# A hybrid attention and mLSTM layer on eight cores: another order ahead of the first u projection

## The chip, the cores and the metric

The kernel runs on the 8 cores of one Trainium2 chip, all with the same program on their own share of the tokens. The metric is the device time in microseconds of the slowest core, taken over one launch. All data is float32; wide products are split into a high part (fp32r) and a remainder, and multiplied in two or three passes.

## The reference

One layer of a diffusion backbone on 512 latent tokens and 256 context tokens, model width 2048. What matters here:

```python
mod = silu(c) @ w_ada + b_ada            # six rows of 2048: shift, scale, gate, twice
h = x * (1 + mod[1]) + mod[0]            # the same for the context tokens
z = h @ w_in                             # q(512) | kv(256) | k_rope(64) | u(1024) | v | o | gates(16)
c_q = rms_norm(z_q) * g_q;  c_kv = rms_norm(z_kv) * g_kv     # x * rsqrt(mean(x^2) + 1e-6)
u = silu(dwconv3(z_u) + b);  gates = cumulative log-sigmoids and running maxima of z_gates + b_gate
y = concat(attention(c_q, c_kv, rope), mlstm(u, v, o, gates)) @ w_out
x = LN(alpha * x + mod[2] * y)
f = (silu(dwconv3(gate)) * up) @ w_down;  x = LN(alpha * x + mod[5] * f)
```

## The kernel before

The program has no tile framework. Each engine has one hand-written instruction stream, and semaphores tie them together. Its stages in order:

1. To about 157 us: the first two rows of `mod` come from 32 parts of `w_ada` of 1 MB each (`wada`, loaded by SP, line 495, in eight groups of four, multiplied in line 1535), and eight "early" units give the columns of k_rope, gates, kv and the first chunk of u.
2. 157 to 441 us: a list of 56 units, `UNITS`. A unit is one 512 KB tile of weights in one of three buffers (`raw`, fetched by SP in line 489), which TensorE works through in the order of the list. A unit is either *split* ("u", half a chunk of 128 columns for all tokens; 48 matmuls in lines 1560 and 1561) or *whole* ("q", "o", "nope", "rope", "uk", for the core's own 66 tokens). Units 9 to 15 are the last early unit and six of q, 16 is u(1,0), 17 o(0,0), 18 u(1,1), 19 and 20 o, 21 u(2,0), 23 u(2,1), 26 u(3,0). A split unit needs a copy by ScalarE (`w_hi`, line 731) and a remainder by VectorE (`w_lo`, line 1049); `SPLIT_AHEAD` says at which earlier unit both engines make them (at 13 for unit 16, at 16 for 18, at 18 for 21, at 23 for 26).
3. Beside stage 2, VectorE multiplies the six later parts of `w_ada` itself: 96 tiles of 512 KB (`dve_w`, five buffers, fetched by POOL in line 648 as buffers come free; one instruction of line 1143 for each). `DVE_ADA` hands so many tiles to each unit. Every 16 tiles make one accumulator (`dve_acc`, two of them by turns), which TensorE sums over partitions (`sum_dve`, line 1636) after unit `SUM_AT[i]`, and VectorE keeps as a row (`keep_mod_row`, line 1176).
4. Also beside it: the gate chain. ScalarE takes Abs, Exp, Ln of the gate rows (lines 824 to 826, the semaphore `soft_ready`), VectorE then runs `gate_step` 0 to 7 (scans and maxima, lines 1100 to 1126, the semaphore `gates_ready`), three steps per unit. The steps start at unit 14.
5. 441 to 624 us: attention, the mLSTM weights, and the value sums, for which 16 tiles of `w_v` (`wv`, two buffers) and 16 of `xnat` are loaded.
6. From 624 us: the output projection and the MLP, whose 148 tiles of 1 MB stream through the `ring`, nine and later ten buffers of 8 KB per partition at the offsets in `SLOTS`. `fetch_stream(n)` waits for whoever used that memory before. Four are fetched beside `wv` at the steps in `STREAM_BESIDE`.

What sets the order around the change: at the 512-token root of kv, ScalarE waits for sums on TensorE, takes Sqrt (line 786), and VectorE a reciprocal of 768 columns (line 1152) and the two products (line 1155); this stands on VectorE at unit 16 behind the remainder of unit 18. The q root is a second Sqrt (line 803) and a small reciprocal (line 1208). SP's queue and POOL's are first in, first out; each fetch waits in its turn.

## Time and profile before

| | us |
|---|---|
| median of 3 runs (slowest core) | 1102.58 (1100.63 to 1103.93) |
| the profiled execution's own time | 1107.65 |
| its span (core 2, the slowest) | 1106.1 |
| spans of the other cores | 1083.9 to 1101.7 |
| TensorE busy in the span | 910.1 (82%) |
| VectorE / ScalarE / POOL busy | 610.7 / 377.1 / 208.4 |
| DMA | 315.74 MB, mean 285 GB/s |

The time of the profiled execution lies 1.55 us above its span. A line of the trace tells when an instruction began, how long it ran, and, in brackets, how long its engine had been idle before it and whose event ended that idle time. The stages of the table of windows carry the mean clock granted to TensorE and the share of time in which the 16 DMA engines were busy.

### The profile page before, as it was taken

The page shows a single profiled execution, that of the slowest core. Times are in us where ns is not written, and L with a number is a line of the kernel's source. Part 1 is how long each engine was busy: PE and PEld are TensorE (multiplying, and loading weights), DVE is VectorE, ACT ScalarE, POOL GpSimd, SP SyncE. Part 2 cuts the span into 40 slices and gives each one's busy share as a digit, 9 for nine tenths or more (in the row PEclk, how much of TensorE's full clock was granted, in tenths as well). Part 3 has the DMA queues.
Part 4 walks back from the last instruction along what each step waited for, and adds up shares of the span by engine and source line. Part 5 has one row for each costly group of instructions (what it writes and reads, how often), then busy time and mean ns, then how long its engine had stood idle before and what let it go on. Part 6 is the DMA issues. An engine that isn't in the chain of part 4 may idle for free.

```text
span 1106.1 us, 12605 instructions; the slowest of 8 cores (1083.9 to 1106.1 us)
## 1 busy us (share of the span) xinstructions
PE 910.1 (82%) x4292; PEld 569.5 (51%) x4292; DVE 610.7 (55%) x612; ACT 377.1 (34%) x401; POOL 208.4 (19%) x213
## 2 busy tenths in 40 slices
PE   3498995877999897879998897989799888876665
PEld 0265571654656876356587554655455555521211
DVE  0223235886457673576764686877987887500003
ACT  0222222431211211222232463677567766400000
POOL 0000011022112220021000000035855544410000
PEclk9898999888888788988899998899999999999998
DMA  8999969399799999677359899699999999999993
GB/s 271 327 330 330 334 213 313 97 299 311 232 289 303 307 286 294 222 223 232 115 168 295 258 321 321 224 335 346 339 332 341 323 334 345 336 337 344 339 339 115
DMA packets 60430, 315.74 MB, mean 285 GB/s; under 512 B 7225, under 2 KB 7873, under 8 KB 36031
## 3 DMA queue, kind: packets, MB, share of 16 engines
q1 hardware_dynamic: 41935, 247.81, 67.8%
q0 software_dynamic: 18432, 67.12, 19.5%
q8 instruction: 36, 0.59, 0.2%
q14 instruction: 27, 0.22, 0.1%
HBM read 314.28 MB, written 0.57 MB: 285 GB/s over the span
## 4 chain that ended last, share of the span: by engine, by line
PE 48%; DMA 27%; DVE 11%; issue 5%; ACT 4%; POOL 2%; SPq 1%; DVEq 0%; POOLq 0%; ACTq 0%
PE ps L1907 15%; DMA ring<-stream 12%; DMA wada<-ada 7%; DMA raw<-z_w 5%; DVE ring_lo L1378 4%; PE ps L1561 4%; PE ps L1526 3%; PE ps L1535 2%; ACT s_hi L946 2%; PE ps L1891 2%; DVE dve_acc L1143 2%; PE ps L1524 2%; PE ps L1560 2%; PE ps L1579 2%; DMA dve_w<-ada 2%
## 5 line engine op out<-in xcount | busy, mean ns | idle before, releaser
L1378 DVE TENSOR_TENSOR ring_lo<-ring,s_hi 128x2048 fp32r<-128x2048 f32 (+1 forms) x107 | 251.1, 2372 | 60.3 <-ACT s_hi L946 60.2
L946 ACT ACTIVATE s_hi<-ring 128x2048 fp32r<-128x2048 f32 (+1 forms) x107 | 197.7, 1862 | 74.6 <-PE ps L1907 62.9
L1907 PE MATMUL ps<-s_hi,x_st 128*128 128x512 f32 (+1 forms) x352 | 142.6, 411 | 31.4 <-DVE ring_lo L1378 31.2
L1907 PE MATMUL ps<-ring_lo,x_st 128*64 128x512 f32 (+1 forms) x352 | 137.4, 400 | 0.0
L1143 DVE SCALAR_TENSOR_TENSOR dve_acc<-dve_w,cT_s,dve_acc 128x1024 f32<-128x1024 f32 x90 | 115.2, 1280 | 28.5 <-DMA dve_w<-ada 23.9
L648 POOL DMA_DIRECT2D dve_w<-ada x96 | 51.4, 536 | 363.6 <-DVE dve_acc L1143 202.5
L2011 PE MATMUL ps<-ring,h_all 128*64 128x512 f32 x352 | 84.3, 601 | 38.3 <-DMA ring<-stream 37.2
L1049 DVE TENSOR_TENSOR w_lo<-raw,w_hi 128x1024 fp32r<-128x1024 f32 x22 | 26.9, 1224 | 156.1 <-ACT w_hi L731 156.1
L1907 PEld LDWEIGHTS ps<-s_hi,x_st 128*128 128x128 f32 (+1 forms) x352 | 58.2, 165 | 77.9 <-issue 50.9
L666 POOL TENSOR_TENSOR conv<-gT,vecs 128x256 f32<-128x256 f32 x11 | 24.4, 2215 | 282.5 <-ACT gT L993 282.5
L1424 DVE TENSOR_TENSOR down_sb<-ps,gate 128x512 f32<-128x512 f32 x2 | 1.4, 692 | 131.6 <-PE ps L2011 131.6
L2011 PEld LDWEIGHTS ps<-ring,h_all 128*64 128x64 f32 x352 | 24.8, 136 | 95.6 <-issue 95.4
L1535 PE MATMUL ps<-wada,cpad 128*32 128x512 f32 x256 | 41.8, 731 | 38.7 <-DMA wada<-ada 38.7
L731 ACT ACTIVATE w_hi<-raw 128x1024 fp32r<-128x1024 f32 x22 | 23.2, 1056 | 146.8 <-DMA raw<-z_w 146.8
L1907 PE MATMUL ps<-s_hi,x_lo 128*66 128x512 f32 x176 | 71.0, 404 | 0.0
L1907 PEld LDWEIGHTS ps<-ring_lo,x_st 128*64 128x64 f32 (+1 forms) x352 | 48.6, 138 | 24.7 <-issue 1.8
L1579 PE MATMUL ps<-raw,h_own 128*66 128x512 f32 x96 | 49.9, 656 | 8.1 <-DMA raw<-z_w 7.1
L1560 PE MATMUL ps<-hT_hi,w_hi 128*128 128x256 f32 x112 | 37.6, 335 | 16.4 <-DVE w_lo L1049 16.4
L1561 PE MATMUL ps<-hT_hi,w_hi 128*128 128x512 f32 x112 | 49.2, 440 | 0.0
L1561 PE MATMUL ps<-hT_lo,w_hi 128*128 128x512 f32 x112 | 49.2, 439 | 0.0
L1561 PE MATMUL ps<-hT_hi,w_lo 128*128 128x512 f32 x112 | 49.0, 437 | 0.0
L1143 DVE SCALAR_TENSOR_TENSOR dve_acc<-late_w,cT_s,dve_acc 128x1024 f32<-128x1024 f32 x30 | 38.4, 1281 | 7.3 <-DMA late_w<-ada 5.6
(281 smaller groups left out, 1622.6 us busy)
## 6 DMA issues: line engine op xcount, KB each, us to landing
ring<-stream SPq DMA_DIRECT2D x148, 1024.0 KB, 14.9
dve_w<-ada POOLq DMA_DIRECT2D x96, 512.0 KB, 7.9
wada<-ada SPq DMA_DIRECT2D x32, 1024.0 KB, 15.4
raw<-z_w SPq DMA_DIRECT2D x56, 512.0 KB, 7.9
late_w<-ada POOLq DMA_DIRECT2D x32, 512.0 KB, 5.5
wv<-w_v SPq DMA_DIRECT2D x16, 512.0 KB, 5.3
xT_s<-xT SPq DMA_DIRECT2D x4, 1536.0 KB, 18.3
xnat_s<-xnat SPq DMA_DIRECT2D x16, 384.0 KB, 8.7
```

The lines of the kernel that those rows point to most:

```text
L648: pool.dma_start(dve_w[m % ADA_SLOTS][:], io["ada25"][i, k]).then_inc(dve_w_in[m % ADA_SLOTS], 16)
L946: nc.scalar.activation(s_hi[:, n % HI, cols], ring[SLOT_OF[n]][:, cols], ACT.Copy).then_inc(s_hi_ready, 1)
L1049: nc.vector.tensor_tensor(w_lo[:, s % 2, :], raw[:, n % RAWS, :], w_hi[:, s % 2, :].bitcast(F32), ALU.subtract).then_inc(lo_ready, 1)
L1143: nc.vector.scalar_tensor_tensor(acc[:], w[:], cT[:, k:k + 1], acc[:], ALU.mult, ALU.add)\
L1378: nc.vector.tensor_tensor(ring_lo[SLOT_OF[n]][:, cols], ring[SLOT_OF[n]][:, cols], s_hi[:, n % HI, cols].bitcast(F32), ALU.subtract).then_ ...
L1526: mm = nc.tensor.matmul(ps[:, 2 * p + i, :], lhs, hh[:, kt, CTX:TOK], start=first, stop=last)
L1535: mm = nc.tensor.matmul(ps[32 * k:32 * k + 32, 6, :], cpad[:, 4 * s + k, :], wada[:, s, k, :], start=(s == 0), stop=(s == 3))
L1560: nc.tensor.matmul(ps[:, 2 + x, 0:CTX], lhs, hh[:, kt, 0:CTX], start=first, stop=last)
L1561: mm = nc.tensor.matmul(ps[:, x, :], lhs, hh[:, kt, CTX:TOK], start=first, stop=last)
L1579: mm = nc.tensor.matmul(ps[0:NT, bank, :], h_own[:, flat(kt, NT)], raw[:, n % RAWS, e * 512:(e + 1) * 512], start=(kt == 0), stop=(kt == K ...
L1907: mm = nc.tensor.matmul(dst[0:rows, :], lhs, w[:, cols], start=first and p == 0, stop=last and p == len(stationary) - 1)
L2011: mm = nc.tensor.matmul(ps[r * OWN:(r + 1) * OWN, c, :], h_all[:, f, :], ring[SLOT_OF[n]][:, cols], start=(f == 0), stop=(f == FC - 1))
```

## The change

- **Gate chain.** ScalarE's Abs, Exp, Ln stand at unit 12 in place of 13, ahead of the copy for unit 16; VectorE's steps start at unit 13 in place of 14. At unit 13 VectorE does its tiles and steps 0 to 2, and makes the remainder for unit 16 only at unit 14.
- **Roots.** rsqrt becomes exp(-0.5 ln(x)) on ScalarE for both roots; both reciprocals on VectorE go. ScalarE's kv root moves ahead of the copy for unit 18, VectorE's kv product ahead of the remainder for unit 18. The silu of the first chunk of u moves to unit 21.
- **Scratch.** `kr_tmp` and `rms_kv` no longer lie on the second accumulator (offset 172), so its first tile waits for an early event (`h_lo_ready`) and not for the kv product; two waits on `normed` go.
- **Tiles.** Units 10 to 14 get two tiles of `dve_w` each in place of one. After unit 16, 77 tiles are spread in place of 82. By unit 20, 25 tiles are done in place of 21; by unit 26, 42 in place of 38; by unit 47, 87 in both.
- **Sums.** `SUM_AT` goes from 21, 25, 32, 40, 46 to 20, 26, 33, 40, 48; the rows are kept a unit later. The transposes of q move ahead of the second sum of `o`. The first row is sent out behind fetch 32 in place of 30.
- **wada and POOL.** The parts use the four buffers in reverse, so that `dve_w` tiles 1 and 2 may be fetched after 29 parts in place of 32.
- **Ring.** Slots 3 to 8 get other offsets and waits; tile 3 is fetched ahead of `xnat`, tile 4 where tile 3 was, and three tiles beside `wv` (at steps 6, 8, 10) in place of four (7, 9, 11, 13).

```diff
-_first = {EARLY1: 5, EARLY1 + 1: 1, EARLY1 + 2: 1, EARLY1 + 3: 1, EARLY1 + 4: 1, EARLY1 + 5: 1, EARLY1 + 6: 1, U1: 3}
+_first = {EARLY1: 5, EARLY1 + 1: 2, EARLY1 + 2: 2, EARLY1 + 3: 2, EARLY1 + 4: 2, EARLY1 + 5: 2, EARLY1 + 6: 1, U1: 3}
...
-Q_TURNED_BY = UNITS.index(("o", 1, 0)) + 1
-SUM_AT = [max(ada_done_after(i) + 1, Q_TURNED_BY) for i in range(IN_STREAM - 1)]
+Q_TURNED_BY = UNITS.index(("o", 0, 1)) + 1
+SUM_AT = [max(ada_done_after(i) + 3, Q_TURNED_BY) for i in range(IN_STREAM - 1)]
...
-SLOTS = [4, 12, 20, 124, 84, 140, 164, 92, 152, 36]
+SLOTS = [4, 12, 20, 152, 124, 140, 92, 84, 164, 36]
...
-STREAM_BESIDE = [7, 9, 11, 13]
+STREAM_BESIDE = [6, 8, 10]
...
-    kr_tmp = at("kr_tmp", [ROPE, LAT], 172)
+    kr_tmp = at("kr_tmp", [ROPE, LAT], 189.5)
...
-    rms_kv = at("rms_kv", [P, TOK], 172)
+    rms_kv = at("rms_kv", [P, TOK], 199)
...
-                    sp.dma_start(wada[:, s], io["ada01"][j, s].rearrange("p (k m) -> p k m", m=512)).then_inc(ada_in[s], 16)
+                    sp.dma_start(wada[:, 3 - s], io["ada01"][j, s].rearrange("p (k m) -> p k m", m=512)).then_inc(ada_in[s], 16)
...
-                if n == min(ada_done_after(1) + 6, NU - 1):
+                if n == min(ada_done_after(1) + 9, NU - 1):
                     send_row(0)
                     fetch_row(2)
...
                 elif n == 3:
+                    sp.wait_ge(dve_ada_done, IN_STREAM * KT)
+                elif n == 4:
                     sp.wait_ge(q_done, 1)
                     sp.wait_ge(k_done, 1)
-                elif n == 4:
+                elif n == 7:
                     sp.wait_ge(y_done, 2)
-                elif n == 6:
+                elif n == 8:
                     sp.wait_ge(w_turned, ML_HEADS)
-                elif n == 7:
-                    sp.wait_ge(y_lo_ready, 2)
-                elif n == 8:
-                    sp.wait_ge(dve_ada_done, IN_STREAM * KT)
...
             sp.dma_start(mask[:], io["mask"]).then_inc(mask_in, 16)
+            fetch_stream(3)
             for k in range(XN):
                 fetch_xnat(k)
...
-            fetch_stream(3)
+            fetch_stream(4)
...
                 if m == 1:
-                    pool.wait_ge(ada_used, 32)
+                    pool.wait_ge(ada_used, 29)
...
-                if c == 1:
-                    act.wait_ge(normed, 2)
-                elif c == 2:
+                if c == 2:
...
             for n in range(EARLY1, NU):
+                if n == U1:
+
+                    act.wait_ge(sum_ready, 1)
+                    own_chain.after(nc.scalar.activation(rms_kv[:], ps[:, 4:6, :].rearrange("p a b -> p (a b)")[:, 0:TOK],
+                                                         ACT.Ln, bias=eps[:], scale=1.0 / KV_LORA))
+                    nc.scalar.activation(rms_kv[:], rms_kv[:], ACT.Exp, scale=-0.5).then_inc(root_ready, 1)
                 if n in SPLIT_AHEAD:
                     hi_part(SPLIT_AHEAD[n])
...
-                if n == EARLY1 + 4:
+                if n == EARLY1 + 3:
 
                     act.wait_ge(biased, 1)
...
                     elif i == 1:
-                        dve.wait_ge(normed, 2)
+                        dve.wait_ge(h_lo_ready, KT)
...
                 elif n == U1:
-                    dve.wait_ge(root_ready, 1)
-                    nc.vector.reciprocal(stat[0:NT, 42:43], stat[0:NT, 41:42]).then_inc(normed, 1)
+                    norm_kv()
+                    lo_part(SPLIT_AHEAD[n])
+                elif n == EARLY1 + 4:
+                    add_tiles(tiles)
+                    tiles = []
                 elif n in SPLIT_AHEAD:
                     add_tiles(tiles[:2])
                     tiles = tiles[2:]
-                if n in SPLIT_AHEAD:
                     lo_part(SPLIT_AHEAD[n])
-                if n == U1:
-                    norm(1, zkv, KVK, V_GKV, rms_kv, TOK)
+                elif n == EARLY1 + 5:
+                    lo_part(SPLIT_AHEAD[EARLY1 + 4])
                 add_tiles(tiles)
...
-                if n > EARLY1 + 4:
-                    while step < min(8, 3 * (n - EARLY1 - 4)):
+                if n > EARLY1 + 3:
+                    while step < min(8, 3 * (n - EARLY1 - 3)):
...
-                elif (kind, c, half) == ("o", 0, 1):
+                elif (kind, c, half) == ("u", 1, 1):
                     pe.wait_ge(narrow_kept, Q_NAT)
                     turn_own(7)
```

## Rows read from the trace of the kernel before

**Rows 1.** Spans of all cores: core, span in us, mean granted TensorE clock.

```profile
core 2: 1106.1 us, clock 0.919
...
core 7: 1083.9 us, clock 0.945
```

**Rows 2.** Stages, core 2: stage, length, busy by engine, clock, DMA share, GB/s.

```profile
190.00:225.00 35.00, 26.57 (x112) 19.68 (x112) 27.62 (x26) 14.80 (x15) 2.65 (x5) 0.85 0.39 127
225.00:283.00 58.00, 44.51 (x196) 29.77 (x196) 44.14 (x45) 12.35 (x17) 14.31 (x27) 0.86 0.98 308
283.00:441.00 158.00, 141.40 (x717) 110.76 (x715) 92.99 (x102) 26.96 (x39) 28.62 (x54) 0.81 0.91 285
719.00:960.00 241.00, 211.37 (x952) 132.19 (x951) 193.49 (x79) 167.08 (x129) 132.90 (x72) 0.99 0.99 337
```

**Rows 3.** TensorE in order of time: start us, us, line, operation, idle before.

```profile
146.24 1.07 PE L1535 MATMUL ps<-wada,cpad 128*32 128x512 f32 x8
...
193.97 0.55 PE L1560 MATMUL ps<-hT_hi,w_hi 128*128 128x256 f32 x1 [4.39 <-DVE w_lo L1049]
...
211.38 0.36 PE L1560 MATMUL ps<-hT_hi,w_hi 128*128 128x256 f32 x1 [3.41 <-DVE w_lo L1049]
...
230.93 0.55 PE L1560 MATMUL ps<-hT_hi,w_hi 128*128 128x256 f32 x1 [5.62 <-DVE w_lo L1049]
...
243.16 1.88 PE L1636 MATMUL ps<-dve_acc,pick_s 128*4 128x512 f32 x4
...
267.01 3.57 PE L1636 MATMUL ps<-dve_acc,pick_s 128*4 128x512 f32 x4 [7.87 <-DVE dve_acc L1143]
```

**Rows 4.** VectorE in order of time, 160 to 230 us, same columns.

```profile
169.78 1.28 DVE L1143 SCALAR_TENSOR_TENSOR dve_acc<-dve_w,cT_s,dve_acc 128x1024 f32<-128x1024 f32 x1 [2.46 <-DMA dve_w<-ada]
...
179.05 1.13 DVE L1231 TENSOR_SCALAR gi<-gi,gbias 4x768 f32<-4x768 f32 x2
...
192.59 1.23 DVE L1049 TENSOR_TENSOR w_lo<-raw,w_hi 128x1024 fp32r<-128x1024 f32 x1 [10.16 <-ACT w_hi L731]
...
198.33 1.75 DVE L1100 SCALAR_TENSOR_TENSOR gf<-gf,soft 4x1536 f32<-4x1536 f32 x1 [3.32 <-ACT soft L826]
...
205.32 1.21 DVE L1108 TENSOR_TENSOR gi<-gi,soft 4x1024 f32<-4x1024 f32 x1
...
209.84 0.16 DVE L1208 RECIPROCAL stat<-stat 66x1 f32<-66x1 f32 x1 [0.17 <-DVE gf L1120]
...
211.16 4.95 DVE L1152 RECIPROCAL rms_kv<-rms_kv 128x768 f32<-128x768 f32 x1
216.21 1.95 DVE L1155 SCALAR_TENSOR_TENSOR zkv<-zkv,vecs,rms_kv 128x768 f32<-128x768 f32 x2
```

**Rows 5.** ScalarE in order of time, 190 to 230 us, same columns.

```profile
192.33 1.47 ACT L824 ACTIVATE soft<-gf 4x1536 f32<-4x1536 f32 x1
...
196.74 1.48 ACT L826 ACTIVATE soft<-soft 4x1536 f32<-4x1536 f32 x1
...
226.09 1.28 ACT L829 ACT_TABLE_LOAD   x1 [15.26 <-DVE gf L1126]
```

**Rows 6.** DMA queues, 170.3 to 180 us: kind, packets, MB, share of time.

```profile
q0 software_dynamic: 576, 2.09, 64.2%
q1 hardware_dynamic: 340, 1.18, 35.2%
```

**Rows 7.** DMA issues, 133 to 133.8 us: tile, queue, size, us to landing.

```profile
wada<-ada SPq DMA_DIRECT2D x1, 1024.0 KB, 12.5
```

**Rows 8.** The chain that ended last, 150 to 300 us: start, us, what.

```profile
247.40 10.69 DMA raw<-z_w
...
282.54 7.25 DMA mod_d<-mod_row
```

**Rows 9.** Waits, 441 to 625 us: who waited for whom, total us, times, longest.

```profile
PE ps L1891 <- DMA wv<-w_v: 6.0, 3, 2.6
```

More of the change, by code:

```diff
@@ L601, in _ @@
                 if k in STREAM_BESIDE:
-                    fetch_stream(4 + STREAM_BESIDE.index(k))
-            for n in range(4 + len(STREAM_BESIDE), NSLOT):
+                    fetch_stream(5 + STREAM_BESIDE.index(k))
+            for n in range(5 + len(STREAM_BESIDE), NSLOT):
                 fetch_stream(n)
@@ L772, in _ @@
                 kind, c, half = UNITS[n]
-                if kind == "u" and half == 0 and c:
+                if kind == "u" and half == 0 and c > 1:
+                    if c == 2:
+                        silu_u(0)
                     silu_u(c - 1)
@@ L782, in _ @@
                     nc.scalar.activation(sq_kv[1][:], zkv[:, 1, :], ACT.Square).then_inc(z_kept, 1)
-                elif n == U1:
-                    act.wait_ge(sum_ready, 1)
-                    nc.scalar.activation(rms_kv[:], ps[:, 4:6, :].rearrange("p a b -> p (a b)")[:, 0:TOK], ACT.Sqrt,
-                                         bias=eps[:], scale=1.0 / KV_LORA).then_inc(root_ready, 1)
                 if n == O_TURN[0] + 1:
@@ L802, in _ @@
                     own_chain.after(nc.scalar.activation(ps[0:NT, 7, :], ps[0:NT, 6, :], ACT.Square, accum_out=stat[0:NT, 40:41]))
-                    nc.scalar.activation(stat[0:NT, 41:42], stat[0:NT, 40:41], ACT.Sqrt, bias=eps[0:NT, :],
-                                         scale=1.0 / Q_LORA).then_inc(root_ready, 1)
+                    own_chain.after(nc.scalar.activation(stat[0:NT, 41:42], stat[0:NT, 40:41], ACT.Ln, bias=eps[0:NT, :],
+                                                         scale=1.0 / Q_LORA))
+                    own_chain.after(nc.scalar.activation(stat[0:NT, 42:43], stat[0:NT, 41:42], ACT.Exp, scale=-0.5))
                 elif (kind, c, half) == ("o", 0, 0):
                     act.wait_ge(normed, 1)
-                    act.wait_ge(sum_ready, 1)
                     nc.scalar.activation(z_nat[:], ps[0:NT, 6, :], ACT.Identity, scale=stat[0:NT, 42:43])\
                       .then_inc(narrow_kept, 1)
-                elif (kind, c, half) == ("o", 1, 0):
+                elif (kind, c, half) == ("o", 0, 1):
                     act.wait_ge(own_turned, 1)
@@ L1148, in add_ada_late, with norm_kv @@
                         len(range(1 + m % 4, IN_STREAM * KT, ADA_SLOTS)) + m // 4 + 1)
-            def norm(r, z, n, v, rms, width):
-                dve.wait_ge(root_ready, r + 1)
-                own_chain.after(nc.vector.reciprocal(rms[:], rms[:]))
-                for k in range(n):
-                    x = z[:, k, :] if width == TOK else z[:, flat(k, NT)]
-                    last = nc.vector.scalar_tensor_tensor(x, x, vec(v + k), rms[:], ALU.mult, ALU.mult)
+            def norm_kv():
+                dve.wait_ge(root_ready, 1)
+                for k in range(KVK):
+                    last = nc.vector.scalar_tensor_tensor(zkv[:, k, :], zkv[:, k, :], vec(V_GKV + k), rms_kv[:], ALU.mult,
+                                                          ALU.mult)
                 last.then_inc(normed, 1)
@@ L1259, in _ @@
                 for i in range(IN_STREAM - 1):
-                    if n == SUM_AT[i] + 1:
+                    if n == SUM_AT[i] + 2:
                         keep_mod_row(i)
@@ L1534, in _ @@
                     for k in range(4):
[L1535 removed]
+                        mm = nc.tensor.matmul(ps[32 * k:32 * k + 32, 6, :], cpad[:, 4 * s + k, :], wada[:, 3 - s, k, :],
                                               start=(s == 0), stop=(s == 3))
@@ L1574, in narrow_unit @@
                 elif m == 0:
-                    pe.wait_ge(root_ready, 2)
+                    pe.wait_ge(root_ready, 1)
                 raw_wait(n)
@@ L1593, in nope_unit @@
                 if c == 0:
-                    pe.wait_ge(normed, 2)
+                    pe.wait_ge(normed, 1)
                 for e in range(2):
@@ L1713, in _ @@
                     sum_dve(dve_after[n])
-            pe.wait_ge(normed, 2)
+            pe.wait_ge(normed, 1)
             pe.wait_ge(row_ready, IN_STREAM - 1)
```

3 lines of the change are left out of this document (1 added, 2 removed).

## The prediction

> **What bounds the kernel now.** I read the spans first: core 2 ends last, at 1106.1 us, with a mean clock of 0.919 against 0.945 on core 7 [rows 1]. Then the stages [rows 2]. From 719 us the DMA engines are busy 0.99 of the time at 337 GB/s: every later MB costs 3.1 us and waits for buffers that the output projection and MLP free. What comes before only sets when that stretch begins, so a microsecond won before 719 us should arrive at the end whole.
>
> The change works mostly at 157 to 283 us. There the DMA share is 0.39 from 190 to 225 and 0.98 from 225 to 283 [rows 2]: some 21 us (0.61 x 35) of idle DMA, and then a stretch that DMA fills. In order of time TensorE shows why [rows 3]: it starts u(1,0) at 193.97, u(1,1) at 211.38, u(2,0) at 230.93, each after an idle wait for VectorE's remainder (4.39, 3.41, 5.62 us), and at 267.01 a sum after 7.87 us of waiting for the last tile of its accumulator. VectorE [rows 4] has the gate steps from 198.33 to 209.67, a reciprocal of 4.95 us, the kv product of 1.95, and the last steps end only at 226, when ScalarE can go on [rows 5]. While VectorE does these it frees no tile buffer, and the DMA engines have nothing to do.
>
> **The change part by part.** Times are on core 2 of the profiled execution, 1107.65 us, which lies 5.07 above the median of 1102.58; I carry the difference over to the median.
>
> *POOL's first fetch.* Two `dve_w` tiles (1.05 MB) may be issued after part 29 (about 137.5 us, three parts of 3.3 us ahead of the end of part 32 at 147.3), while the last part, issued at 133.5, needs 12.5 us to land [rows 7], at 146.0, and is used at 146.24 [rows 3]. 1.05 MB at 338 GB/s (2.09 and 1.18 MB in 9.7 us, [rows 6]) is 3.1 us. So the cost is between 0 (all hidden) and 3.1 us. I take +1.0: core 2 has 0.2 us to spare, but the slack is a matter of the core. Nothing comes back, since tile 3 waits for the last h in either kernel.
>
> *Tiles of units 10 to 14.* Software (q0) transfers, the tiles, get 64% while q1, the unit weights, get 35% [rows 6]: 0.524 MB at 215 GB/s is 2.43 us a tile. Tile 4 is there at 169.78 [rows 4], so tile 7 lands at 177.1, 8 at 179.5, 10 at 184.4. VectorE then does tile 8 to 180.8, the key rotation (2.0 us), tiles 9 and 10 to 185.7, and the gate bias (two pairs of 1.13, now starting at 179.05 [rows 4]) to 188.0. This is 6.8 us later than the 181.2 now. It is the price of doing three more tiles, with their landing, ahead of the bias.
>
> *Gate chain.* ScalarE's chain takes 5.9 us from 192.33 to 198.22 [rows 5]. Now it stands behind the copy of unit 16; moved ahead it starts at 188.1 and ends at 194.0. On VectorE steps 0 to 2 (198.33 to 203.9, as 5.6 us) then end at 199.7, and the remainder for unit 16, now queued behind them, takes 1.23 us to 200.9. TensorE starts u(1,0) at 201.0 and not 193.97: **+7.0 us**. Queued behind the wait for `soft_ready` are that remainder on VectorE and, on ScalarE, the copy for unit 16 (its weights land near 191). VectorE goes on: two tiles (2.6) 203.5, steps 3 to 5 (4.35, from 205.32 to 209.67) 207.9, one tile 209.2, steps 6 and 7 (some 4.0: a scan of 1.3 and four short ones) 213.2, kv product (1.95) 215.1, remainder (1.23) 216.4. The 4.95 and 0.16 us of reciprocals are gone. TensorE starts u(1,1) at 216.5, **+5.1**.
>
> *Roots.* On ScalarE two Sqrt become two Ln and two Exp. The trace shows Exp and Ln back to back without a load between (the chain ends in Ln at 196.74) and table loads of 1.28 us [rows 5]; with Abs, Exp, Ln, Exp in one run, four of six loads between 190 and 240 us fall away, 5.1 us, and two calls of about 0.9 us come in. ScalarE is idle for over 15 us there (the wait at 226.09), so on the path this is worth nothing beside the reciprocals; without that cover it would still be a gain. The Trainium skill (ScalarE: Activation LUTs, What ACT_TABLE_LOAD costs) puts a switch at about 2.66 us, a drain included; by that the loads removed would be 10.6 us in place of 5.1. No sum here changes with it.
>
> *From unit 18 to 26.* Units 18 to 20 take 13.93 us (211.38 to 225.31), so unit 20 ends at 230.4. The first sum now comes next: between 1.8 and 3.6 us by the two sums shown (the first took 1.8 at the high clock level of 2.4 GHz, the other 3.57 near the lower of 1.2), taken 1.9. TensorE has just worked without a pause, so I take the first. The wait of 5.62 before u(2,0) goes, as the remainder for it can be ready at about 226. u(2,0) starts at 232.3. It and the column transposes took 12.2 us from 230.93 to 243.16, after an idle wait; without one I take 11.2, end 243.5. The kernel now stands at 245.04 there, its sum included: **-1.5**. Then o(1,1) frees the buffer for unit 26, whose weights were issued at 247.40 and took 10.69 us [rows 8]; now 245.5, landed 256.2, copy and remainder 2.7 us, u(3,0) at 258.9. TensorE's own work ends before, at 257.6 (14.1 us from 245.04 to 259.14). The kernel now starts u(3,0) at 270.58, after the wait of 7.87 and a sum of 3.57. With the sum moved behind u(3,0), 11.7 less 2.0 makes **-9.7**.
>
> Is there DMA time for it? By unit 26 the plan wants four more tiles (6.3 us at 338 GB/s), and it is to be done 9.7 us earlier: 16 us more of busy DMA, from the 21 us now idle. VectorE has 25 tiles done near 231 us where it now has 17 (to 16 at 229, one more beside), so the buffers are asked for earlier. It fits, with little over.
>
> *283 to 441 us.* The send of the first row holds SP for 7.25 us ahead of the weights of u(4,0) [rows 8]; behind fetch 32 it holds those of a whole unit that has slack. Two more sums stop waiting. Bounds 0 and -4; I take **-2**.
>
> *Clock.* Core 2 has 0.81 from 283 to 441 with TensorE busy 141.4 of 158 us, against 0.86 before [rows 2]. Denser work may bring the lower level earlier; bounds 0 and +4, taken **+2**.
>
> *Ring.* Tile 3 (3.1 us of DMA) goes out near 436 us beside late tiles and `xnat`: 0 to +3, taken **+0.5**. Beside `wv` one of four tiles is gone; TensorE waits there three times, 6.0 us in all [rows 9]. A quarter is **-1.5** (bounds -3 and 0). The ring is full by 700 us either way, so nothing else comes of it.
>
> Sum: +1.0 - 9.7 - 2 + 2 + 0.5 - 1.5 = -9.7. On the median 1102.6 - 9.7 = **1093**.
>
> **The rivals.**
> 1. *Tiles land slower.* If both kinds of queue share evenly, a tile takes 3.1 us and not 2.43; tile 10 lands at 188.4 and everything from the bias on is 4.0 us later, while the weights get more. The lead on DMA shrinks with it. 1102.6 - 5.7 = 1097. For it: the change asks for more tiles in just this stretch. Against: 64 to 35 in [rows 6]. The Trainium skill (DMA: Bandwidth & Descriptors, Queues, rings and completion order) has each engine go round the queues packet by packet, which speaks for an even share; the trace does not agree, with 64.2% against 35.2%. Chance 0.18.
> 2. *The sum's wait comes back as another.* If DMA, not the sum, ends u(3,0)'s wait (DMA is at 0.98 in that stretch), the weights of unit 26 land when they do now and the late start of u(1,0) eats the lead: 1102, no change. The change then doesn't do what it says. Chance 0.10.
> 3. *Slower, by the clock.* TensorE without its waits is granted the lower level more. The price is on view: core 2 is 22 us longer than core 7 at 0.919 against 0.945 [rows 1], about 0.85 us for 0.001. If the mean on the slow core falls by more than 0.012 (below 0.907), the 9.7 us are used up; at 0.904 the time is 1102.6 - 9.7 + 12.7 = 1105.6. It decides in 225 to 441 us. Against: long dense stretches now keep 0.99 (719 to 960). Chance 0.09.
> 4. *More than forecast.* The chain starts sooner because tiles 7 to 10 are already there (bias at 184, 4 us won), and waits between 283 and 441 us go as well: 1087. Chance 0.09.
>
> My forecast of 1093, from 1088 to 1098, has 0.54.
>
> **How the numbers follow.** A measurement tells 0.3% (3.3 us) from no change. Faster: forecast, rival 1 and rival 4, 0.81. Same: rival 2, 0.10. Slower: rival 3, 0.09. The range: bounds of the terms around 1093 reach down to 1085 (all favourable parts of the ring, the waits and no front cost) and up to 1100, which takes in rival 1 and leaves out 2 and 3.
>
> **What would show it.** Right: POOL's second fetch near 137.5 and TensorE's last part at 146 to 149; bias near 188; u(1,0) *later* than 193.97, at 199 to 202; no reciprocal of 4.95; the first sum ahead of u(2,0) without a wait; u(3,0) started at 256 to 262; DMA share over 0.6 from 190 to 225. Wrong: a DVE or DMA wait of over 5 us ahead of u(3,0); the share from 190 to 225 still near 0.4; a mean clock on the slowest core below 0.907; or wv waits as long as now.

## The result, and the profile after

The changed kernel takes 1091.62 us in the median of four executions, against 1101.61 for the kernel before on the same chip. The ratio is 0.9891, with an interval of 0.9859 to 0.9922: 12 us faster, where 1093 was forecast against 1102.58. In some executions of most kernels one die ran at a lower clock and took longer (here one of 1116.39 us, so that the medians lie 10 us apart where the ratio says 12); such executions are left out of all ratios and times compared below, and of the profile of v_cs, which is of this kind, only cores 0 to 3 are read. The profiled execution took 1090.06 us; the spans of its cores lie between these two:

```profile
core 3: 1088.5 us, clock 0.944
core 4: 1070.3 us, clock 0.951
```

Core 3 is the slowest here. I show core 2, since its rows answer to those shown of before, and give means over all eight cores where a difference is worked out. First the stages of core 2, which answer to [rows 2]. The columns are the stage, its length, busy time of TensorE, its weight loads, VectorE, ScalarE and POOL, the granted clock, the DMA share and GB/s:

```profile
190.00:225.00 35.00, 21.22 (x90) 16.70 (x89) 28.61 (x31) 12.24 (x15) 5.27 (x10) 0.76 0.65 218
225.00:283.00 58.00, 56.20 (x280) 38.24 (x278) 40.38 (x41) 14.50 (x21) 12.47 (x24) 1.00 0.98 314
283.00:441.00 158.00, 136.63 (x722) 99.29 (x722) 95.45 (x112) 29.62 (x46) 28.15 (x53) 0.96 0.94 307
719.00:960.00 241.00, 212.39 (x955) 127.37 (x955) 176.80 (x72) 151.48 (x120) 126.48 (x72) 0.98 1.00 339
```

From 190 to 225 us TensorE works *less* than before (21.22 us against 26.57) and the DMA engines more (0.65 against 0.39). That is the trade of the change. From 225 to 283 us TensorE works 56.20 us in place of 44.51. In the last stage TensorE and DMA do the same as before, with DMA at 1.00.

TensorE of core 2 in order of time, which answers to [rows 3]:

```profile
147.38 1.06 PE L1536 MATMUL ps<-wada,cpad 128*32 128x512 f32 x8
...
202.26 0.55 PE L1561 MATMUL ps<-hT_hi,w_hi 128*128 128x256 f32 x1 [11.33 <-DVE w_lo L1049]
...
217.52 0.35 PE L1561 MATMUL ps<-hT_hi,w_hi 128*128 128x256 f32 x1 [2.46 <-DVE w_lo L1049]
...
231.37 1.88 PE L1637 MATMUL ps<-dve_acc,pick_s 128*4 128x512 f32 x4
...
256.39 0.68 PE L1561 MATMUL ps<-hT_hi,w_hi 128*128 128x256 f32 x1
...
265.22 1.88 PE L1637 MATMUL ps<-dve_acc,pick_s 128*4 128x512 f32 x4
```

u(1,0) starts at 202.26 after a wait of 11.33 us, the longest to the end of the units. Neither sum (line 1637) waits here, and u(3,0) starts at 256.39 without a wait, where the kernel before had 270.58.

VectorE of core 2, which answers to [rows 4]:

```profile
185.55 1.28 DVE L1143 SCALAR_TENSOR_TENSOR dve_acc<-dve_w,cT_s,dve_acc 128x1024 f32<-128x1024 f32 x1 [2.13 <-DMA dve_w<-ada]
186.75 1.13 DVE L1232 TENSOR_SCALAR gi<-gi,gbias 4x768 f32<-4x768 f32 x2
...
195.10 1.75 DVE L1100 SCALAR_TENSOR_TENSOR gf<-gf,soft 4x1536 f32<-4x1536 f32 x1 [3.58 <-ACT soft L826]
...
200.89 1.23 DVE L1049 TENSOR_TENSOR w_lo<-raw,w_hi 128x1024 fp32r<-128x1024 f32 x1 [0.24 <-DVE soft L1105]
...
214.31 1.93 DVE L1153 SCALAR_TENSOR_TENSOR zkv<-zkv,vecs,rms_kv 128x768 f32<-128x768 f32 x2
```

The price of the front is legible in four steps: a wait for the last tile ahead of the bias, the bias, the wait for ScalarE's chain, and the gate steps, all ahead of the remainder that TensorE waits for. ScalarE of core 2, which answers to [rows 5]:

```profile
189.09 1.48 ACT L824 ACTIVATE soft<-gf 4x1536 f32<-4x1536 f32 x1 [16.44 <-DVE gf L1232]
190.64 1.28 ACT L825 ACT_TABLE_LOAD   x1
191.94 1.48 ACT L825 ACTIVATE soft<-soft 4x1536 f32<-4x1536 f32 x1
...
197.37 0.90 ACT L770 ACTIVATE rms_kv<-ps,eps 128x768 f32<-128x768 f32 x1
198.37 0.84 ACT L772 ACTIVATE rms_kv<-rms_kv 128x768 f32<-128x768 f32 x1
```

Between the end of the Abs (190.57) and the start of the Exp (191.94) lie 1.37 us, 1.28 of them the table load. The Trainium skill (ScalarE: Activation LUTs, What ACT_TABLE_LOAD costs) gives about 2.66 us for a switch, half of it a drain; here the whole gap was 1.37 us, and the measurement decides. The root pair costs 1.74 us and is done long before VectorE comes to the product at 214.31.

The DMA queues of core 2 from 170.3 to 180 us, which answer to [rows 6] (packets, MB, share of time):

```profile
q0 software_dynamic: 524, 1.91, 68.9%
q1 hardware_dynamic: 266, 0.94, 32.1%
```

The tiles still get the larger share. But in the stage from 283 us there is a second change, which the prediction priced at 4 us at most. SP's queue of core 2, where the first row is sent (line 517), its bias fetched (line 513), and the weights are fetched (line 489):

```profile
270.76 1.11 SPq L489 DMA_DIRECT2D raw<-z_w  x2
277.79 0.27 SPq L517 DMA_DIRECT2D mod_d<-mod_row  x1
283.75 0.27 SPq L513 DMA_DIRECT2D mod_row<-bias  x1
284.11 13.90 SPq L489 DMA_DIRECT2D raw<-z_w  x5
```

SP stands still from 272 to 284 us, yet the DMA engines are full in the next 17 us. Here is that stretch, after:

```profile
283.00:300.00 17.00, 16.18 (x73) 10.65 (x74) 11.88 (x13) 3.19 (x3) 3.68 (x7) 1.00 1.01 327
```

and before:

```profile
283.00:300.00 17.00, 15.54 (x72) 11.75 (x71) 3.71 (x3) 4.45 (x6) 0.53 (x1) 0.81 0.60 188
```

Before, DMA was at 0.60 there and VectorE did three things in 17 us. The send is why: SP issued the write at 282.54 [rows 8] and stood until it had landed, so that the next weights were asked for at 290.28. ScalarE's copy of them came at 294.9, and VectorE, which is first in, first out, stood at their remainder. Behind it stood the tiles, and POOL got no buffer to fill:

```profile
296.13 1.23 DVE L1049 TENSOR_TENSOR w_lo<-raw,w_hi 128x1024 fp32r<-128x1024 f32 x1 [14.91 <-ACT w_hi L731]
```

That is 6.8 us (0.40 x 17) of idle DMA on core 2, gone after.

There is a third difference, at the very front. The two tiles that POOL now fetches early share DMA with the weights of the last early unit, and ScalarE waits for these. Its copy before and after:

```profile
149.78 1.06 ACT L731 ACTIVATE w_hi<-raw 128x1024 fp32r<-128x1024 f32 x1 [1.76 <-DMA raw<-z_w]
...
152.56 1.06 ACT L730 ACTIVATE w_hi<-raw 128x1024 fp32r<-128x1024 f32 x1 [3.39 <-DMA raw<-z_w]
```

The last h stands behind that copy, and VectorE's first tile, with all of POOL's further fetches, behind the last h: it starts at 160.03 in place of 157.25 on core 2, and at 159.5 in place of 156.9 in the mean of the cores.

**One table for all kernels.** Two measures stand in it beside the starts of units. One is the DMA time left idle: from windows of every core, length times one less the DMA share, mean of the eight. The other is what was moved from 157 to 392 us: length times GB/s, summed. Starts of units are means over the eight cores from the timelines; the end of the units is the end of the last split matmul. All in us but the MB; the rows go by the last column. v_cs, read on four cores, is not in it.

| kernel | u(1,0) | u(3,0) | u(4,0) | idle DMA 190-225 | 270-315 | MB 157-392 | end of units |
|---|---|---|---|---|---|---|---|
| before | 193.5 | 268.9 | 294.7 | 19.9 | 6.7 | 64.7 | 411.6 |
| e_four | 191.3 | 268.1 | 293.0 | 20.9 | 6.7 | 64.5 | 410.7 |
| e_send | 200.9 | 255.9 | 292.7 | 11.9 | 7.0 | 67.1 | 403.8 |
| b_sums | 191.2 | 256.8 | 283.6 | 19.6 | 4.0 | 67.0 | 402.7 |
| e_root | 200.4 | 261.8 | 288.8 | 16.4 | 0.5 | 68.9 | 397.5 |
| e_sums | 200.6 | 258.9 | 285.0 | 11.3 | 0.3 | 69.2 | 396.5 |
| **after** | 202.6 | 256.5 | 284.4 | 11.8 | 0.2 | 69.8 | 394.5 |
| v_both | 193.5 | 255.3 | 282.9 | 9.6 | 0.4 | 70.2 | 393.5 |
| e_tiles | 193.9 | 247.5 | 274.1 | 12.1 | 3.5 | 69.8 | 392.9 |
| e_ringpool | 200.1 | 254.4 | 281.7 | 11.6 | 0.0 | 70.4 | 392.2 |
| v_s | 200.7 | 254.7 | 282.3 | 12.0 | -0.1 | 70.7 | 391.4 |
| e_chain | 192.9 | 254.5 | 281.7 | 10.2 | 0.3 | 71.3 | 389.2 |
| v_ts | 194.2 | 246.7 | 274.6 | 12.1 | 0.1 | 71.9 | 386.5 |

After against before: 5.1 MB more by 392 us, at 307 GB/s 16.6 us, and the units end 17.1 us earlier. The units need the same weights and tiles in every kernel, so megabytes moved by 392 us tell when they end, within about 2 us (they don't order kernels that lie closer: e_tiles and after both moved 69.8 MB). This is a measure of progress and not by itself a cause; the two columns ahead of it tell where the megabytes were lost. The start of u(1,0) tells nothing of the end. Starts differ by some 2 us between executions whose code is the same up to there (u(1,0) at 202.6 in after, at 200.6 to 200.9 in e_sums, e_send and v_s), so a difference of that size to the changed kernel tells little.

### The profile page after: what moved, and what is told of

The parts are those of the page before. It is cut to its first block, busy times and chain, and to the rows that moved or that the text cites. A ratio compares the mean times of both kernels' runs of the same rounds, so it can differ in the third digit from the quotient of the medians.

```text
span 1088.5 us, 12600 instructions; the slowest of 8 cores (1070.3 to 1088.5 us)
## 1 busy us (share of the span) xinstructions
PE 889.1 (82%) x4292; PEld 552.4 (51%) x4292; DVE 606.4 (56%) x610; ACT 372.9 (34%) x399; POOL 208.1 (19%) x213
## 4 chain that ended last, share of the span: by engine, by line
PE 43%; DMA 32%; DVE 12%; issue 5%; ACT 4%; POOL 2%; DVEq 0%; SPq 0%; POOLq 0%; ACTq 0%
PE ps L1908 15%; DMA ring<-stream 12%; DMA wada<-ada 7%; DMA dve_w<-ada 6%; DVE ring_lo L1379 4%; DMA raw<-z_w 4%; PE ps L1562 3%; DVE dve_acc L1143 3%; ACT s_hi L946 2%; DMA wv<-w_v 2%; PE ps L1536 2%; PE ps L1892 2%; PE ps L1527 2%; PE ps L1561 1%; PE ps L2012 1%
## 5 line engine op out<-in xcount | busy, mean ns | idle before, releaser
L1561 PE MATMUL ps<-hT_hi,w_hi 128*128 128x256 f32 x112 | 34.0, 303 | 25.7 <-DVE w_lo L1049 25.7
L1580 PE MATMUL ps<-raw,h_own 128*66 128x512 f32 x96 | 46.0, 614 | 7.0 <-DMA raw<-z_w 6.9
L1562 PE MATMUL ps<-hT_hi,w_hi 128*128 128x512 f32 x112 | 45.2, 404 | 0.0
L1562 PE MATMUL ps<-hT_hi,w_lo 128*128 128x512 f32 x112 | 45.1, 402 | 0.0
L1562 PE MATMUL ps<-hT_lo,w_hi 128*128 128x512 f32 x112 | 45.0, 401 | 0.0
```

Of the source, the lines that this page charges most:

```text
L1561: nc.tensor.matmul(ps[:, 2 + x, 0:CTX], lhs, hh[:, kt, 0:CTX], start=first, stop=last)
L1562: mm = nc.tensor.matmul(ps[:, x, :], lhs, hh[:, kt, CTX:TOK], start=first, stop=last)
L1580: mm = nc.tensor.matmul(ps[0:NT, bank, :], h_own[:, flat(kt, NT)], raw[:, n % RAWS, e * 512:(e + 1) * 512], start=(kt == 0), stop=(kt == K ...
```

## The experiments

Diffs are against the changed kernel ("-" is its line) unless said otherwise. Each ratio is to the kernel before, on the chip of its group; e_sums to e_tiles ran on one chip, b_sums to v_both on a second, e_ringpool to v_cs on a third, the changed kernel by itself in the first comparison.

**e_sums: the sums put back by their old rule**, which with the new spread of tiles puts them after units 21, 24, 31, 38 and 46.

```diff
-Q_TURNED_BY = UNITS.index(("o", 0, 1)) + 1
-SUM_AT = [max(ada_done_after(i) + 3, Q_TURNED_BY) for i in range(IN_STREAM - 1)]
+Q_TURNED_BY = UNITS.index(("o", 1, 0)) + 1
+SUM_AT = [max(ada_done_after(i) + 1, Q_TURNED_BY) for i in range(IN_STREAM - 1)]
...
-                    if n == SUM_AT[i] + 2:
+                    if n == SUM_AT[i] + 1:
```

> The changed kernel with the sums put back: after units 21, 24, 31, 38, 46, and the rows kept one unit later in place of two. Theory (the late sums are the largest gain): TensorE waits 4 to 8 us for the accumulator ahead of a sum before u(3,0), which then starts at 262 to 266 us and not at 257; 1096 to 1099 us. Rival (the lead in tiles already removed that wait): no wait over 1 us at the sum, u(3,0) within 2 us of the changed kernel's, 1091 to 1093 us.

Measured: 0.9913 (0.9879 to 0.9947). The first two sums, at 242.4 and 256.7 us on core 2, don't wait even so; only the third does:

```profile
332.49 2.72 PE L1637 MATMUL ps<-dve_acc,pick_s 128*4 128x512 f32 x3 [5.02 <-DVE dve_acc L1143]
```

So the wait of 7.87 us in [rows 3] stays away without the late sums too. With more tiles done by then, there is nothing left to wait for. The later sums are worth some 2 us here (end of units 396.5 against 394.5), not resolved by the ratios.

**b_sums: the kernel before, with late sums and the row sent behind fetch 33.**

```diff
-SUM_AT = [max(ada_done_after(i) + 1, Q_TURNED_BY) for i in range(IN_STREAM - 1)]
+SUM_AT = [max(ada_done_after(i) + 3, Q_TURNED_BY) for i in range(IN_STREAM - 1)]
...
-                    if n == SUM_AT[i] + 1:
+                    if n == SUM_AT[i] + 2:
...
-                if n == min(ada_done_after(1) + 6, NU - 1):
+                if n == min(ada_done_after(1) + 9, NU - 1):
```

> The kernel before with the later sums alone: after units 21, 27, 34, 42, 48, rows kept two units later, the first row sent behind fetch 33. Theory (the lead in tiles had removed the wait in the changed kernel, but here there is no lead, so the late sums remove it): the wait of 6 to 8 us ahead of the second sum goes, u(3,0) starts at 260 to 264 us in place of 269, and half of it lasts to the end: 0.5 to 0.8% faster than before. Rival (DMA is the bound of that stretch whatever the sums do): u(3,0) a few us earlier, the end of the units within 2 us, within 0.2% of before.

Measured: 0.9954 (0.9928 to 0.9979). u(3,0) comes at 256.8, as early as in the full change, with u(1,0) at 191.2. But the DMA idle at 190 to 225 us stays at 19.6, and the missing megabytes show up later:

```profile
300.86 0.55 PE L1560 MATMUL ps<-hT_hi,w_hi 128*128 128x256 f32 x1 [5.98 <-DVE w_lo L1049]
```

Of the 12.1 us won at u(3,0), 8.9 are left at the end of the units. An early start on TensorE doesn't tell that the tiles are on time: they can still be owed.

**e_chain: the gate chain put back behind the copy and the remainder of unit 16.**

```diff
-                if n == EARLY1 + 3:
+                if n == EARLY1 + 4:
                     act.wait_ge(biased, 1)
...
-                elif n == EARLY1 + 4:
-                    add_tiles(tiles)
-                    tiles = []
...
-                elif n == EARLY1 + 5:
-                    lo_part(SPLIT_AHEAD[EARLY1 + 4])
...
-                if n > EARLY1 + 3:
-                    while step < min(8, 3 * (n - EARLY1 - 3)):
+                if n > EARLY1 + 4:
+                    while step < min(8, 3 * (n - EARLY1 - 4)):
```

> The changed kernel with the gate chain put back: ScalarE's part at unit 13 behind the copy for unit 16, VectorE's remainder for unit 16 at unit 13, its steps from unit 14. Theory (moving the chain ahead costs 7 to 11 us at u(1,0) and gives back less than that later): u(1,0) starts at 194 to 197 us in place of 202 to 205, u(2,0) 2 to 5 us earlier, 1087 to 1091 us. Rival (the early chain is what frees u(2,0)): ScalarE's exp of the gates holds up the copy for unit 21 again, u(2,0) starts later than in the changed kernel, 1093 to 1097 us.

Measured: 0.9834 (0.9775 to 0.9893), a median of 1087.20 us. u(1,0) is back at 192.94 with half the wait; u(1,1) waits longer, since the remaining steps and the product are still ahead of it:

```profile
192.94 0.55 PE L1556 MATMUL ps<-hT_hi,w_hi 128*128 128x256 f32 x1 [5.13 <-DVE w_lo L1049]
...
211.62 0.55 PE L1556 MATMUL ps<-hT_hi,w_hi 128*128 128x256 f32 x1 [5.88 <-DVE w_lo L1049]
```

u(3,0) starts 2.0 us and the units end 5.3 us earlier than in the changed kernel. In the ratios the gain over the changed kernel is 0.6%, with intervals that just overlap. That the early chain is a cost in this kernel is likely, not settled (see v_cs below).

**e_root: Sqrt and both reciprocals put back, in the new places.**

```diff
-                    own_chain.after(nc.scalar.activation(rms_kv[:], ps[:, 4:6, :].rearrange("p a b -> p (a b)")[:, 0:TOK],
-                                                         ACT.Ln, bias=eps[:], scale=1.0 / KV_LORA))
-                    nc.scalar.activation(rms_kv[:], rms_kv[:], ACT.Exp, scale=-0.5).then_inc(root_ready, 1)
+                    nc.scalar.activation(rms_kv[:], ps[:, 4:6, :].rearrange("p a b -> p (a b)")[:, 0:TOK], ACT.Sqrt,
+                                         bias=eps[:], scale=1.0 / KV_LORA).then_inc(root_ready, 1)
...
                 dve.wait_ge(root_ready, 1)
+                nc.vector.reciprocal(stat[0:NT, 42:43], stat[0:NT, 41:42])
+                own_chain.after(nc.vector.reciprocal(rms_kv[:], rms_kv[:]))
```

> The changed kernel with Sqrt on ScalarE and the two reciprocals on VectorE put back, in the order of the changed kernel. Theory (VectorE is the bound from 190 to 225 us, so the reciprocals are on the path): u(1,1) and u(2,0) start 4 to 5 us later, u(3,0) 2 to 5 us later, 1094 to 1097 us. Rival (other work hides them): u(3,0) within 1 us, 1091 to 1093 us.

Measured: 0.9903 (0.9874 to 0.9933). The reciprocal stands ahead of the remainder of u(1,1), and there it is in full:

```profile
220.37 0.55 PE L1561 MATMUL ps<-hT_hi,w_hi 128*128 128x256 f32 x1 [7.93 <-DVE w_lo L1047]
```

u(1,1) is 2.9 us later than in the changed kernel, and 5.0 later than in e_sums (215.8), which ran on the same chip and has the same code up to there. u(3,0) is 5.3 us later than in the changed kernel, and the idle DMA time from 190 to 225 us is 4.6 us longer, about the length of the reciprocal. Then some of it is made up: 3.0 us are left at the end of the units, and the ratio doesn't tell it from the changed kernel.

**e_tiles: one tile for each of units 10 to 14, as before.** The places of the sums and of the send are worked out from the spread of tiles, so they move with it: the sums to 21, 27, 34, 42 and 48, the send behind fetch 33.

```diff
-_first = {EARLY1: 5, EARLY1 + 1: 2, EARLY1 + 2: 2, EARLY1 + 3: 2, EARLY1 + 4: 2, EARLY1 + 5: 2, EARLY1 + 6: 1, U1: 3}
+_first = {EARLY1: 5, EARLY1 + 1: 1, EARLY1 + 2: 1, EARLY1 + 3: 1, EARLY1 + 4: 1, EARLY1 + 5: 1, EARLY1 + 6: 1, U1: 3}
```

> The changed kernel with one tile in place of two at each of units 10 to 14 (82 tiles after unit 16 again). Theory (the tiles fill idle DMA time and their lead is worth more than the late gate bias): bias near 183 us, u(1,0) 5 us earlier at about 198, but u(3,0) and the end of the units later by 2 to 6 us, 1094 to 1097 us. Rival (the extra tiles only delay the chain): u(1,0) earlier and all behind it too, 1086 to 1090 us.

Measured: 0.9871 (0.9820 to 0.9922), no worse than with the tiles. Every unit from u(1,0) to u(4,0) comes 9 to 13 us *earlier* than in the changed kernel: the bias, which no longer waits for more tiles to land, ends at 180.6 in the mean of the cores in place of 189.3. (At u(2,0) some 2 of the 13 us are the first sum, now behind it.) Then, on core 2:

```profile
294.25 0.55 PE L1561 MATMUL ps<-hT_hi,w_hi 128*128 128x256 f32 x1 [7.90 <-DVE w_lo L1049]
```

and in its windows:

```profile
283.00:300.00 17.00, 9.10 (x31) 5.83 (x30) 7.37 (x7) 4.24 (x4) 2.90 (x6) 0.77 0.80 280
```

SP stands from 273 to 284 us to send the row (6.7 us for VectorE's row, 3.9 for the write), at a point where the units are now further on. Of a lead of 10.3 us at u(4,0) 1.6 are left at the end of the units. This was the clue to the best version below.

**e_four: sums, chain, roots and tiles undone together**, the four diffs above in one; only the scratch, `wada`, POOL, the ring and the place of the sent row stay changed.

> The changed kernel with four of its parts undone at once: sums, gate chain, roots and tiles of units 10 to 14. What is left is the order around the kv product (ahead of the remainder for unit 18), the two silus together, the early transposes of q, the first row sent three fetches later, POOL's early fetch and the ring. Theory (the four are the change): within 0.3% of before, u(3,0) near 268 us. Rival (one of the small moves left carries much of the gain, as each part undone alone gave back at most 4 us): 0.4 to 0.9% faster than before.

Measured: 1.0034 (1.0004 to 1.0064): the whole gain is gone. All old marks are back on core 2, the sum's wait among them, and a new one, as the product and the reciprocal now stand ahead of the remainder of u(1,1):

```profile
216.26 0.55 PE L1556 MATMUL ps<-hT_hi,w_hi 128*128 128x256 f32 x1 [12.26 <-DVE w_lo L1047]
...
265.43 3.57 PE L1632 MATMUL ps<-dve_acc,pick_s 128*4 128x512 f32 x4 [6.35 <-DVE dve_acc L1141]
```

Undone one at a time, the four moved the ratio by +0.22, -0.57, +0.12 and -0.20%, in sum by less than nothing, and none of them clear of the intervals; undone together by +1.4%. I read this as the parts covering for each other: the late sums hide missing tiles, as b_sums shows, and the tiles in hand hide early sums, as e_sums shows.

**e_ringpool: ring slots and POOL's early fetch put back.**

```diff
-SLOTS = [4, 12, 20, 152, 124, 140, 92, 84, 164, 36]
+SLOTS = [4, 12, 20, 124, 84, 140, 164, 92, 152, 36]
...
-STREAM_BESIDE = [6, 8, 10]
+STREAM_BESIDE = [7, 9, 11, 13]
...
-                    pool.wait_ge(ada_used, 29)
+                    pool.wait_ge(ada_used, 32)
```

with the waits and places of the ring's fetches of the kernel before.

> The changed kernel with the ring's slots, waits and fetch order put back, and POOL's early fetch too. The two act far apart: POOL before 170 us, the ring after 430 us, so the trace tells them apart. Theory (as forecast): the key rotation's input is ready 0 to 1 us earlier, and TensorE waits for wv three times again, 6 us in all in place of some 3; together 1 to 2 us slower. Rival (the ring's tile 3 beside xnat costs what it saves): within 1 us of the changed kernel from end to end.

Measured: 0.9875 (0.9826 to 0.9924). From the end of the units to the end of the span there are 687.8 us (mean of the cores) against 688.2 after, and TensorE waits for wv 3.6 us in the mean with the old four tiles beside it, 4.4 with the new three. The ring's edit is worth nothing that can be seen. POOL's is a cost at the front: from TensorE's last part of `wada` to VectorE's first tile 9.4 us pass here, as in the kernel before (9.6) and in b_sums (9.5), and 11.0 to 12.3 in every kernel with the early fetch. Little of it lasts: against v_s, on the same chip, VectorE's first tile is 2.0 us earlier, the end of the bias 0.6, and u(3,0) 0.3.

**e_send: the first row sent behind fetch 29.** The unit is the second accumulator's last, plus 6 as in the kernel before and not plus 9; with the new spread of tiles this is three fetches earlier than 32.

```diff
-                if n == min(ada_done_after(1) + 9, NU - 1):
+                if n == min(ada_done_after(1) + 6, NU - 1):
```

> The changed kernel with the first row sent behind fetch 29 in place of 32 (three units earlier, as the kernel before had it relative to the first accumulator's last tile). Theory (SP stands 7 us before it can fetch on, and the place of it decides which unit waits): a wait of 3 to 8 us ahead of u(4,0) at 283 to 295 us, 2 to 4 us slower than the changed kernel. Rival (three buffers of weights cover it): within 1 us of the changed kernel.

Measured: 1101.49 and 1101.03 us, beside 1106.24 before (0.9955, from two executions and without an interval). Everything to u(3,1) is as in the changed kernel (271.1 against 271.7), and u(4,0) is 8.3 us later. SP waits 19.2 us for a row that isn't made yet:

```profile
SPq L516 <- DVE mod_row L1175: 19.2, 1, 19.2
```

and TensorE waits for the weights queued behind it:

```profile
286.93 3.27 PE L1580 MATMUL ps<-raw,h_own 128*66 128x512 f32 x4 [7.19 <-DMA raw<-z_w]
```

The idle DMA time from 270 to 315 us is back at 7.0, as in the kernel before. The ratio is 0.9955 where the changed kernel has 0.9891, and the units end 9.3 of the 17.1 us later: more than half of the gain hangs on this one number. It is lost here by a wait for the row, where the kernel before had only the write to wait for.

**v_both: the same work on VectorE in another order.** The bias stands ahead of the tiles at unit 12 (not shown in the diff), the remainder of unit 16 ahead of the gate steps, the remainder of unit 18 ahead of the product.

```diff
                 elif n == EARLY1 + 4:
                     add_tiles(tiles)
                     tiles = []
+                    lo_part(SPLIT_AHEAD[n])
...
-                elif n == EARLY1 + 5:
-                    lo_part(SPLIT_AHEAD[EARLY1 + 4])
...
-                    norm_kv()
                     lo_part(SPLIT_AHEAD[n])
+                    norm_kv()
```

> The changed kernel with VectorE's order mended: the gate bias ahead of the two tiles of unit 12, the remainder for unit 16 ahead of gate steps 0 to 2, the remainder for unit 18 ahead of the kv product. Theory (u(1,0) is late only because VectorE reaches its remainder behind tiles and steps): u(1,0) starts at 194 to 197 us, u(2,0) 3 to 5 us earlier than in the changed kernel, 0.3 to 0.6% faster than it. Rival (VectorE's whole work to the remainder for unit 21 is what counts, not its order): u(1,0) earlier, u(2,0) and all behind it within 1 us, the same time as the changed kernel.

Measured: 0.9868 (0.9835 to 0.9900). The first wait is down from 11.33 to 4.14 us, and the second is up:

```profile
193.60 0.55 PE L1560 MATMUL ps<-hT_hi,w_hi 128*128 128x256 f32 x1 [4.14 <-DVE w_lo L1049]
...
212.78 0.55 PE L1560 MATMUL ps<-hT_hi,w_hi 128*128 128x256 f32 x1 [7.46 <-DVE w_lo L1049]
```

u(1,0) comes 9 us earlier and u(3,0) 1.2 (7 and 0.6 against e_send, on the same chip). The hope that the order alone would carry the 9 us on is refuted: VectorE has the same amount to do by u(2,0), and TensorE meets it there.

**v_s, v_ts, v_cs: the send taken apart.** Sending the row and fetching the next bias row stood together, so SP waited for VectorE and then for the write to land. v_s parts them and puts both later.

```diff
-                if n == min(ada_done_after(1) + 9, NU - 1):
-                    send_row(0)
-                    fetch_row(2)
+                if n == 36:
+                    send_row(0)
+                if n == 40:
+                    fetch_row(2)
```

v_ts is v_s with the diff of e_tiles (and with it the sums of e_tiles), v_cs is v_s with that of e_chain.

> The changed kernel with the first row sent behind fetch 36 and the next row's bias fetched behind fetch 40, so that SP waits neither for the row nor for the write. Theory (SP's stand of some 11 us near 272 to 284 us still holds up weights): SP does not wait for the row, u(4,0) within 1 us, the end of the units 2 to 4 us earlier, 0.2 to 0.4% faster than the changed kernel. Rival (the stand is covered there): within 1 us.

> One tile in place of two at units 10 to 14, and the row sent as in v_s. Theory (one tile each won 9 us by u(3,0), and the wait of 8 to 10 us at 294 us is SP standing for the row): no such wait, the end of the units at 383 to 388 us in place of 393, 0.7 to 1.0% faster than the changed kernel. Rival (DMA is the bound behind u(3,0), so the lead in tiles has to be paid for there): another wait of the same length for weights or tiles comes in its place, 0 to 0.3% faster.

> The gate chain in its old place, two tiles at units 10 to 14, and the row sent as in v_s. Theory: as the changed kernel with the chain put back (0.9834 of before), another 1 to 3 us by the end of the units. Rival (nothing waited for SP there): the same as it.

v_s: 1084.31 and 1085.35 us beside 1097.87 before (0.988, from two executions and without an interval). Its units end 3.1 us before those of the changed kernel, 0.8 before those of e_ringpool on the same chip. For a kernel that still has its tiles early, the send at fetch 32 cost little.

v_cs: 0.9854 (0.9801 to 0.9907), no better than e_chain alone. It took 1079.90 to 1084.89 us, which doesn't tell it from v_s. On cores 0 to 3 its units end at 388.5 us in the mean, those of v_s on the same cores at 390.9: the old place of the chain wins 2.4 us there, too little for the times to resolve.

v_ts: **0.9825 (0.9784 to 0.9867), 1079.31 us against 1097.87**, the best version. Of the 9.8 us by which u(4,0) comes earlier than in the changed kernel, 8.0 now last to the end of the units. SP of core 2 doesn't stand any more:

```profile
272.13 16.84 SPq L489 DMA_DIRECT2D raw<-z_w  x4
289.06 0.28 SPq L517 DMA_DIRECT2D mod_d<-mod_row  x1
289.44 14.62 SPq L489 DMA_DIRECT2D raw<-z_w  x4
304.22 0.27 SPq L513 DMA_DIRECT2D mod_row<-bias  x1
```

The DMA idle from 270 to 315 us is 0.1 in place of 3.5, and u(3,0) starts at 246.7, 22 us before the kernel before.

## Why the prediction came out right, and where its steps did not

The time is right: 1093 forecast, 1091.62 measured, a gain of 9.7 us against 10 by the medians and 12 by the ratio. The mean of the eight spans fell by 13.4 us (1096.1 to 1082.7), which is the figure to set the terms against, as the profiled execution of before lay 5 us over its median. The terms that make it up are partly others than those of the prediction.

| term | forecast | measured (mean of cores) |
|---|---|---|
| POOL's first fetch (to VectorE's first tile) | +1.0 | +2.6 |
| from there to u(3,0), less a sum of 1.9 moved behind it | -9.7 | -13.1 |
| from u(3,0) to the end of the units, clock included | -2 and +2 | -6.6 |
| ring, and all behind the units | +0.5 and -1.5 | +3.7 |
| sum | -9.7 | -13.4 |

That the sum came out so near is in part luck. From u(3,0) on, 6.6 us were won where nothing net was forecast, and 3.7 lost where 1.0 was to be won; the two nearly cancel. The step that failed is the one from 283 to 441 us.

- **POOL's first fetch: right in size, wrong in path.** The fetch was issued at 139.20 on core 2, not 137.5. The last part was not held up: it is used at 147.2 in the mean of cores against 147.3. What was held up are the weights of the last early unit, and by them VectorE's first tile: +2.6 us, within the bounds of 0 and 3.1. By e_ringpool against v_s only 0.3 of it is left at u(3,0), less than the +1.0 carried to the end.
- **The price of the front: close in each step, 1 us short.** On core 2 the bias ended at 188.9 (forecast 188.0), the chain at 195.0 (194.0), u(1,0) started at 202.26 (201.0), u(1,1) at 217.52 (216.5), the first sum at 231.37 (230.4). The error is the landing of the last tile ahead of the bias, behind a wait of 2.13 us; the third tile and those behind it were asked for 2.8 us later than before. In the mean of cores u(1,0) came 9.1 us later, where 7.0 were forecast. Rival 1 asked for 4 us; the share of the queues, 68.9% to 32.1%, stayed on the forecast's side.
- **To u(3,0): more than forecast, through a shorter stretch.** On core 2, from the end of the sum (233.3) to u(3,0) 23.1 us passed, where 26.6 were forecast. TensorE had clock 1.00 from 225 to 283 us, where before it had 0.86.
- **"It fits, with little over": too strict.** The forecast wanted 16 us of the idle DMA from 190 to 225 us. Only 8.1 (19.9 to 11.8) were used, and u(3,0) was met all the same. b_sums meets it with next to none of them (19.6). The tiles are owed by the sums and the end of the units, not by u(3,0).
- **"283 to 441 us: -2": the step that failed.** The prediction took the send for a wait of 7.25 us "that has slack" after the move, and bounded the gain at 4. It priced SP's stand, and not what stood behind it: the copy, the remainder, the tiles and POOL, with DMA at 0.60 for 17 us in the trace of before. It measured -6.6 us, and 6.5 us of idle DMA went from 270 to 315 us. e_send brings them all back (7.0), with 8.3 us at u(4,0), by moving the send alone.
- **"Clock +2": wrong in sign and in kind.** The clock rose from 0.81 to 0.96 on core 2 from 283 to 441 us. But the gain isn't its gift: e_chain went from u(4,0) to the end of the units in 107.5 us in the mean, with a clock of 0.88 on core 2; the changed kernel took 110.1, with 0.96. The faster clock came back as waits (9.9 us of them in that stretch, against 4.0, mean of the cores). In this stretch, with DMA at 0.98 (e_chain) and 0.96 in the mean of the cores, the clock didn't set the time. Rival 3 was built on the difference of two cores of one run, and no run showed its price.
- **"A microsecond won before 719 us should arrive whole": not quite.** Of 17.1 us at the end of the units 13.4 arrived. 1.8 were lost before the first use of c_kv, 1.6 after 673 us. The waits for wv on core 2 went from 6.0 to 4.0 us:

```profile
PE ps L1892 <- DMA wv<-w_v: 4.0, 3, 1.9
```

  But in the mean of the cores they stayed (4.3 before, 4.4 after), and from the first product with wv to the last 63.6 and 63.7 us passed. So the -1.5 of the ring term was core 2's alone, and gave nothing in the mean. e_ringpool shows that the ring isn't the cause of the loss; what is stays open, and such differences behind the units vary between the kernels here by some us with no edit there.
- **What the parts are worth** the prediction didn't ask. It priced one path and gave its gain to the chain, the tiles, the reciprocals and the sums together. e_four bears that out, but the early tiles cost more than they bring once the send is out of the way (v_ts ends its units 4.9 us before v_s, and takes 1078.70 to 1081.23 us against 1084.31 and 1085.35). The early chain is likely a cost too, of a few us at the end of the units (5.3 in e_chain against the changed kernel, 2.4 in v_cs against v_s), but no time shows it beyond its interval.

## What to carry to other kernels

Where DMA is the bound in the end, ask of each stretch how much DMA time it leaves idle and what it will have moved by a given time, not when a TensorE unit starts: in thirteen kernels megabytes by 392 us gave the end of the units within about 2 us, the start of the first unit did not. Look for the idle slices one by one, as a hole of 7 us vanishes in the mean of a stage of 158 us. In a first-in first-out queue a small transfer with two waits (for its data, and for its landing) is priced by the weights behind it, and by all that stands behind these on the other engines: part the two, and put each where its wait is over.
